# Eight unread TensorE products in two waits between attention and experts

**Profiler page.** The page is one execution under the profiler, slowest core; times in us unless marked ns, Lnnn a source line. Parts: engine busy times, 40 slices in busy tenths (PEclk is TensorE's granted clock), DMA queues, the critical chain, the costliest instruction groups (busy, mean ns, idle before and its releaser), DMA issues.

```text
span 2058.9 us, 20985 instructions
## 1 busy us (share of the span) xinstructions
PE 1936.7 (94%) x7744; PEld 926.1 (45%) x7745; DVE 422.1 (21%) x835; ACT 278.9 (14%) x549; POOL 110.2 (5%) x63
## 2 busy tenths in 40 slices
PE   7999999999899999999899999999999999999995
PEld 3545554444444443334254555544445334444331
DVE  0141100312421121212301411003124111212125
ACT  2111250100211110000111113301001101111000
POOL 3000003000300000000030000030003000000000
PEclk9999999999899999999999999999999999999998
DMA  9543333355499999999764333333645999999994
GB/s 345 178 140 117 127 107 131 115 186 191 162 420 421 421 421 421 420 422 421 324 241 148 123 123 123 123 123 123 244 147 231 421 421 421 421 421 421 421 421 179
DMA packets 78032, 555.16 MB, mean 270 GB/s; under 512 B 9536, under 2 KB 9920, under 8 KB 11488
## 3 DMA queue, kind: packets, MB, share of 16 engines
q1 hardware_dynamic: 74304, 538.08, 65.8%
q10 hardware_dynamic: 3136, 11.97, 1.5%
q0 software_dynamic: 480, 3.63, 0.4%
HBM read 551.55 MB, written 2.10 MB: 269 GB/s over the span
## 4 chain that ended last, share of the span: by engine, by line
issue 91%; POOL 5%; PE 2%; DMA 1%; DVE 1%; POOLq 0%; SPq 0%; DVEq 0%
POOL xs L596 2%; POOL xs L595 2%; PE pp L868 1%; DMA ring<-in_w_in 1%; POOL proj L618 0%; POOL yT L614 0%; PE pb L856 0%; POOL yT L616 0%; POOL yT L615 0%; DVE xs L1636 0%; DVE xs L1634 0%; DVE xs L1274 0%; POOL rstd L628 0%; SPq L493 0%; POOLq L589 0%
## 5 line engine op out<-in xcount | busy, mean ns | idle before, releaser
L868 PE MATMUL pp<-ring,xT 128*128 128x512 f32 (+1 forms) x1536 | 655.5, 583 | 7.7 <-DMA ring<-in_w_in 7.1
L868 PEld LDWEIGHTS pp<-ring,xT 128*128 128x128 f32 x1536 | 289.4, 192 | 327.4 <-issue 306.8
L1112 PE MATMUL pp<-ring,xT 128*64 128x512 f32 x1488 | 372.3, 594 | 5.9 <-DMA ring<-in_w_up 5.8
L1112 PEld LDWEIGHTS pp<-ring,xT 128*64 128x64 f32 x1488 | 120.6, 137 | 218.2 <-issue 216.6
L1157 PE MATMUL pb<-ring,ra 128*64 128x512 f32 x720 | 180.0, 596 | 25.4 <-DMA ring<-in_w_down 21.5
L881 PE MATMUL pp<-ring,yT 128*128 128x512 f32 x384 | 167.6, 599 | 9.3 <-ACT yT L733 6.7
L1559 DVE TENSOR_TENSOR yT<-yT,pp 128x512 f32<-128x512 f32 x128 | 87.6, 687 | 376.7 <-PE pp L1144 376.7
L1088 PEld LDWEIGHTS pb<-proj,xs 128*128 128x128 f32 x1024 | 120.0, 197 | 21.3 <-issue 21.1
L1112 PE MATMUL pp<-proj,xT 128*64 128x512 f32 x368 | 128.3, 594 | 0.2 <-DMA kvup<-in_w_up 0.2
L1088 PE MATMUL pb<-proj,xs 128*128 128x128 f32 x1024 | 125.4, 283 | 0.0
L881 PEld LDWEIGHTS pp<-ring,yT 128*128 128x128 f32 x384 | 73.4, 192 | 101.0 <-issue 97.9
(11 more groups left out here) (225 smaller groups left out, 1170.8 us busy)
## 6 DMA issues: line engine op xcount, KB each, us to landing
ring<-in_w_up SPq DMA_DIRECT2D x96, 1024.0 KB, 14.0
ring<-in_w_gate SPq DMA_DIRECT2D x90, 1024.0 KB, 21.0
ring<-in_w_down SPq DMA_DIRECT2D x90, 1024.0 KB, 18.7
ring<-in_w_in SPq DMA_DIRECT2D x88, 1024.0 KB, 4.7
ring<-in_w_o SPq DMA_DIRECT2D x32, 1024.0 KB, 4.7
proj<-in_w_gate SPq DMA_DIRECT2D x26, 1024.0 KB, 20.9
proj<-in_w_down SPq DMA_DIRECT2D x26, 1024.0 KB, 18.4
proj<-in_w_up SPq DMA_DIRECT2D x20, 1024.0 KB, 13.6
```

What stands on the lines that cost most here:

```text
L868: last = mm(pp[2 * (c % 2) + t][:, 0:w], xT[:, k, t * P:(t + 1) * P], w_slice(u, kk, w), start=(k == 0), stop=(k == KT - 1))
L1112: last = mm(bank[rows, :], x[:, k, rows], w_slice(u + side, kk), start=(k == 0), stop=(k == KT - 1))
```

**Old kernel.**

| what | value |
|---|---|
| median of 3 runs | 2065.84 us (2062.99 to 2067.25) |
| profiled execution's own time | 2061.21 us |
| its span | 2058.9 us |
| mean granted TensorE clock | 0.984 of full |
| TensorE matmul busy | 1936.7 us, 94% |
| VectorE busy | 422.1 us, 21% |
| ScalarE busy | 278.9 us, 14% |
| HBM traffic | 269 GB/s over the span, up to 422 in a slice |

**Reference program.**

```python
for l in range(DEPTH):
    mix = jnp.einsum('bsm,md->bsd', jnp.concatenate([y_sb, y_ret, y_dsa], axis=-1), w_o[l])
    x = layer_norm(DEEPNORM_ALPHA * x + mix, ln1_g[l], ln1_b[l])
    ffn = grouped_moe(x, w_router, w_gate[l], w_up[l], w_down[l])
    x = layer_norm(DEEPNORM_ALPHA * x + ffn, ln2_g[l], ln2_b[l])
```

**Modification.** Two runs of four products each are put into TensorE's instructions, in each layer. They multiply the identity with the first 512 columns of the residual stream and write pp[2], which nothing reads before it is filled again. The first run stands between the router's products of tile 0 and the transposes of tile 1, the second between the fold and the wait for `chosen`.

```diff
+                def idle_run(count):
+
+
+                    for _ in range(count):
+                        mm(pp[2][:, :], ident, xs[:, 0, 0:NW], start=True, stop=True)
+
                 pe.wait_ge(mix_added, l * WO_CHUNKS + WO_CHUNKS - 1)
                 pe.wait_ge(wr_clear, 1)
                 route(0)
+                idle_run(4)
                 transpose_x(1, 1)
                 route(1)
                 pe.wait_ge(route_copied, l + 1)
@@
                 last.then_inc(folded, 1)
+                idle_run(4)
 
 
                 pe.wait_ge(chosen, l + 1)
```

**After the run.** New time over old: 0.9982, so close to no change.

| what | before | with the change |
|---|---|---|
| median | 2063.88 us, 20 runs (2058.56 to 2070.93) | 2058.94 us, 20 runs (2056.91 to 2063.28) |
| ratio to before | | 0.9982, 95% interval 0.9974 to 0.9991 |
| profiled execution's own time, span | 2061.21, 2058.9 us | 2062.51, 2060.2 us |
| mean granted TensorE clock | 0.984 | 0.988 |
| TensorE matmul busy | 1936.7 us | 1949.1 us |

The kernel became faster by 4.9 us by the medians, by 3.7 us by the ratio (0.18%, interval 0.09 to 0.26%). The two profiled executions can't be compared by their spans: that of before lay 2.7 us under its median, that of after 3.6 us above. They are compared by the stretch that the change touches.

What follows compares the result with a forecast made beforehand. The prediction took the touched stretch as a serial chain, with TensorE waiting and then running at half clock. 7.4 us at best less 1.4 gave 2065.8 - 6.0, about 2060 us, between 2056 and 2065.

Steps and rivals of the forecast that it cites:

- That the products fit their waits: In each layer's two waits of 3.88 and 4.13 us, four products cost about 3.5 us, leaving 0.3 to 0.6.
- What the transposes give: Behind the first wait, tile 1's 16 transposes end 1.7 us earlier, of which copies leave about 1.1 us.
- What the counts and the gather give: Behind the second wait, counts and first gather at full clock save about 2.6 to 3.0 us.
- the best price: First gather's 64 records at 0.107 us each, a quarter of the 512-column rate, 6.8 us in all.
- The second layer: Same stretch in layer 1, where the clock rose sooner within the gather: about 3.4 us saved in all.
- at best: Saving over both layers before any deduction: 7.4 us.
- The deduction of 1.4 us: At the second wait, the clock may fall before the products, which then outlast it by a microsecond or so.
- That the rest passes to the end: After the gather, the remaining 6.0 us reaches the total, since the first freed ring places start the experts' transfers.
- faster by over 0.2%: Whole kernel time falls by more than 0.2%: chance 0.63.
- within 0.2%: Whole kernel time stays within 0.2% of before: chance 0.28.
- The strongest way to a slower kernel: Second wait: clock stays down, products take 7.0 us, 2.9 late per layer, about 2069 us; slower by over 0.2%: 0.09.

Runs made afterwards that it cites:

- second series: The changed kernel unaltered, timed again beside the kernel before (median 2067.14 us): 2058.75 us over 5 runs, ratio 0.9964 (0.9951 to 0.9977).

**Why the prediction was right.**

**The main cause.** In the kernel before, TensorE idles in two waits of about 4 us in each layer, for the norm of tile 1 and for the choice of experts, and the work behind each wait starts at a granted clock of 0.50 (1.2 GHz). The change fills both waits with four unread products each, and the work behind them runs at 1.00 (2.4 GHz). The stretch from the router's first product to the first expert product fell from 27.1 and 26.7 us in the two layers to 23.4 and 23.4, 6.9 us in all (6.0 in a second pair of profiles). Controls show it. With the same products of 32 columns instead of 512 the waits stayed mostly idle, the clock was down behind them, and the kernel took 2065.2 us beside 2064.5 before. With only the four products of the first wait (2060.6 us) the work behind the first wait gained and that behind the second did not; with only those of the second wait (2062.5 us) it was the other way round.

This agrees with the Trainium skill, *TensorE: Matmul & The Clock Gate*, "What's actually happening": "the default state is throttled, and activity releases the throttle."

**That the products fit their waits** was forecast from a price of about 3.5 us in waits of 3.88 and 4.13 us. They took 3.70 and 3.68 us at the full clock and left 0.25 and 0.60 us idle. Right.

**What the transposes give** was put at 1.1 us in the first layer, since the copies by ScalarE and VectorE take part of the 1.7 us. The time from the first router product to the first count product shrank by 1.18 us there and by 1.47 in the second layer, while the transposes alone shrank from 3.58 to 1.97. Right.

**What the counts and the gather give** was put at 2.6 to 3.0 us in the first layer. It was 2.48 us (11.36 to 8.88): the gather took 7.49 us for 64 records, 0.117 each, not the 0.107 that the best price gave, and between count and gather VectorE's building of the one-hot matrix now ends last, a wait of 0.40 us. The second layer, forecast at 3.4 us in all, gave 3.23. Slightly oversized terms, in the right order.

**Small slips in the working.** The terms add up to 7.1 to 7.5 us and not to 7.4 "at best", and 64 records at eleven per microsecond are 5.8 us and not 5.9. The clock of the kernel before was full again at 543 us, not only at 545. DMA did not stand still in the first wait: from 522 to 525 us it moved 238 to 418 GB/s, and only then nothing. None of this moves the forecast by more than a few tenths of a microsecond.

**The deduction of 1.4 us** for a clock that falls before the second run (the four products behind the fold), whose products then outlast the wait by about a microsecond: the event is real. In one of four stretches profiled with the change the products took 5.38 us instead of 3.68, and the counts came 0.94 us later. So the size of one such event was right. At one in four its mean cost is 0.5 us for both layers, 0.94 / 4 x 2, a third of what was taken off; four stretches are few for such a rate.

**That the rest passes to the end.** The stretches gave 6.9 and 6.0 us, forecast 6.0; the medians moved by 4.9 us, the ratio by 3.7 us (1.9 to 5.4), forecast 5.8. A second series gave 7.4 us by its ratio. The weights' ring absorbs nothing that shows: with twice the products after the fold the stretches grew by 6.9 us against the change and the time by 8.7 us, and the experts' stage of layer 1 took 474.7 us before and 475.0 or 475.1 with the change. That the first comparison shows less than the stretches is not explained by one cause that the runs prove. A kernel put beside itself differed by 0.14%, 2.9 us, which is large enough for it, and the rest of the span (all but the two stretches) lay between 2004 and 2013 us in seven of eight profiles, mostly by clock falls in other waits. One such wait, for ScalarE's copy ahead of the output projection, has the same instructions in each layer: the time from its end to the first router product was 114.3 us where the clock stayed up and up to 117.3 where it fell. In the layer ahead of any difference between the kernels it already took 114.3 to 117.3 us. The times of whole executions follow the clock too: of 35 executions of the kernel before, those under 2061 us had a mean granted clock of 0.984 or 0.985, those over 2068 us one of 0.980 to 0.982. One pattern stays open. In layer 1 that time was 114.3 us in the three profiles without products behind the fold and 115.7 to 117.3 in the five with them, so up to 3 us of the gain may be given back there.

The Trainium skill, on the same page in "What's actually happening", tells that the clock gate watches activity in windows that run freely and don't start anew with a kernel, so that the same kernel is measured with 6, 11 or 14 slow products. The 114.3 to 117.3 us in identical code would fit that; no run here shows the phase itself.

**How much of the nearness is luck.** The forecast of 2060 us started from a median of three executions, 2065.8; over twenty it is 2063.9, from where the forecast gain leads to 2057.9 us. Measured were 2058.9. The gain lies at the border that was put between "faster by over 0.2%" (0.63) and "within 0.2%" (0.28): 0.18% by the ratio, 0.24% by the medians.

**The strongest way to a slower kernel** was a clock that is down when the second run starts and stays down: products of 7.0 us, 2069 us in all. Its first half happens. Its second half was not seen: in the three stretches (of eight profiled with a second run of full products) where the clock was down in that run, it was back before the counts, and counts and gather took 8.8 us, as at the full clock. The products mend the clock that they meet, at the price of 0.9 us, or of 1.7 us where twice as many stood there.

**What to carry to other kernels.**

Where an engine chain leaves TensorE idle for a few microseconds and products follow that are themselves on the chain, price the wait by the granted clock of the windows behind it, not by the wait alone: here each microsecond of work at 0.50 cost about half a microsecond, 3 to 4 us per layer. Fill such a wait with work that ends before the wait does, and expect that it will sometimes overrun; nothing here absorbed what it overran. Four products of 32 columns were too few and eight of 512 too many; whether fewer than four of 512 would do, with more room for a fallen clock, no run shows. For a gain of 0.2%, judge by the stretch in the trace and by controls that differ in one thing, since the kernel beside itself moved by 0.14%.

**What the runs showed of the hardware that was not expected.**

- The clock fell without a long idle gap. In the second profile of the changed kernel it fell at about 530.4 us (0.68 in that microsecond), after a stretch in which the longest idle gap in the rows shown is 0.68 us, but which holds only the router's short products and the fold. In the microseconds 528 and 529 TensorE was busy for 0.64 and 0.47. The Trainium skill, *TensorE: Matmul & The Clock Gate*, "HAM oscillation — how this bites in real kernels", ties such falls to idle gaps between products, there in waits for DMA; here a fall also followed a thinly filled stretch.
- In the kernel before, too, the second fall of layer 0 came about 0.1 us after the fold's last product, so the 4.13 us of idleness behind it did not bring the clock down. It stayed down through them and came back at about 542.7 us, deep in the gather. Where it fell in the changed kernel, with four products in the wait, it was back at about 533.8 us, before the counts.
- The clock rises behind transposes alone. In the kernel before it was 0.50 from the start of tile 1's 16 transposes (525.68 us) and 1.00 again at about 529.0 us (0.98 in the microsecond from 529), with nothing but these transposes on TensorE in between.
- The same eight records of 512 columns took 3.68 us at the full clock and 5.38 us where the clock was down for part of them, to the same hundredth in two kernels; sixteen took 7.11 and 8.62 us.
- After a loop turn TensorE once began some 5.1 us later than in the other profiles, with nothing in the profile that it waited for. One execution of eight shows it.
